# Small products, clears and loads around the stages of a two-layer hybrid decoder trunk

### What is the reference?

```python
for layer in range(DEPTH):                                # 2
    h = rms_norm(x, norm1_w[layer])                       # (256, 1024)
    p_ssm = h @ wl[:, c1:c2]                              # its last 8 columns: dt
    ...
    x = x + merged @ w_out[layer]
    h2 = rms_norm(x, norm2_w[layer])
    x = x + (swiglu(h2, ...) if layer % 2 == 0 else moe_swiglu(h2, router, ...))
return rms_norm(x, final_norm_w)

def moe_swiglu(x, router, wg, wu, wd):
    logits = x @ router                                   # (256, 8)
    top_v, top_i = lax.top_k(logits, 2)
    gates = ...                                           # softmax of the two, spread over 8
    for e in range(8):
        out = out + gates[..., e:e+1] * swiglu(x, wg[e], wu[e], wd[e])
```

### What was edited?

- The products with eight columns (dt in both layers, the router) are made in pairs: each has 64 rows of output and a 128 by 64 stationary piece, so there are 64 of them where there were 32. The router's loop goes over channels outside, tokens inside.
- The scaling of x in a norm is done in two halves of 512 columns, each with its own signal; TensorE turns the first half without the second.
- x comes in by one DMA instead of two.
- The clears for the first expert are put ahead of the router's result on VectorE.
- ScalarE runs a sigmoid on one column ahead of the experts.
- TensorE's gather waits for the first two of four one-hot products; the first expert product waits for the first half of the low part of the rows only, the third quarter for the second half.
- VectorE reads the fullest count after the first one-hot products and not after the experts.
- In layer 0 two quarters of gate rows are moved behind the four head pairs of the first core stage.

```diff
@@ -201,7 +201,7 @@
-PER = dict(sumsq=2, rstd=2, xn=2, hT=4,
+PER = dict(sumsq=2, rstd=2, xn=4, hT=4,
            dt_raw=1, dt_na=1, dt_exp=1, dt_u=1, dt_ln=1, a_exp=1, dt_done=2, a_bcast=2, cs_sb=1, cs_exp=1,
@@ -542,16 +542,19 @@
             if n == 0:
-                eng.wait_ge(sem(f"xin{tt}"), 16)
+                eng.wait_ge(sem("xin"), 16)
             elif n % 2:
-        def overflow(eng, experts):
+        def rows_of_fullest(eng):
             eng.wait_ge(sem("e_flag"), 1)
-            most = eng.value_load(flag[0:1, 0:1], min_val=0, max_val=T)
+            return eng.value_load(flag[0:1, 0:1], min_val=0, max_val=T)
+
+        def overflow(eng, experts, most):
+
             with eng.If(most > P):
@@ -573,8 +576,9 @@
                 for tt in range(TT):
-                    need(pe, "xn", n, tt + 1)
                     for j, b in enumerate(banks):
+                        if j % 2 == 0:
+                            need(pe, "xn", n, 2 * tt + j // 2 + 1)
                         for i in range(2):
@@ -670,14 +674,21 @@
+            def eight_columns(b, k, w):
+
+                for tt in range(TT):
+                    for p0 in (0, 64):
+                        t0 = tt * P + p0
+                        m = mm(b[p0:p0 + 64, 8 * tt:8 * tt + 8], hT[:, k, t0:t0 + 64], w[:, k, :],
+                               start=k == 0 and tt == 0, stop=k == KT - 1, skip_group_check=True)
+                return m
+
             def ssm(l):
                     need(pe, "hT", 2 * l, k // 2 + 1)
-                    for tt in range(TT):
-                        m = mm(b[:, 8 * tt:8 * tt + 8], hT[:, k, tt * P:(tt + 1) * P], wdt[:, k, :],
-                               start=k == 0 and tt == 0, stop=k == KT - 1, skip_group_check=True)
+                    m = eight_columns(b, k, wdt)
                 full(m, ("dt", l))
@@ -955,11 +966,13 @@
                         v_up_of(l)
-                    if tt == 0 and c in (1, 2):
+                    if l and tt == 0 and c in (1, 2):
                         gate_rows(l, 0, 1, (c + 1,))
                     gate_rows(l, 1, 1, (0,))
+                elif l == 0:
+                    gate_rows(l, 0, 1, (2, 3))
                 for g in range(2):
@@ -1227,11 +1240,9 @@
                 pe.wait_ge(sem("router"), 16)
-                for tt in range(TT):
-                    for k in range(KT):
-                        need(pe, "hT", 2 * DEPTH - 1, k // 2 + 1)
-                        m = mm(b[:, 8 * tt:8 * tt + 8], hT[:, k, tt * P:(tt + 1) * P], router[:, k, :],
-                               start=k == 0, stop=k == KT - 1)
+                for k in range(KT):
+                    need(pe, "hT", 2 * DEPTH - 1, k // 2 + 1)
+                    m = eight_columns(b, k, router)
                 full(m, ("route",))
@@ -1245,7 +1256,7 @@
-                pe.wait_ge(sem("m_onehot"), 4 * g + 4)
+                pe.wait_ge(sem("m_onehot"), 4 * g + 2)
                 for j in range(2):
@@ -1256,6 +1267,7 @@
                 pe.wait_ge(sem("m_xf"), 2 * g + 2)
+                pe.wait_ge(sem("m_onehot"), 4 * g + 4)
                 for tt in range(TT):
@@ -1299,8 +1311,8 @@
                             hi, lo = ring(i)
-                            if q == 0 and kind == "g" and ch == 0:
-                                pe.wait_ge(sem("m_xl"), 2 * (e + p) + 2)
+                            if q in (0, 2) and kind == "g" and ch == 0:
+                                pe.wait_ge(sem("m_xl"), 2 * (e + p) + 1 + q // 2)
                             if q == 0 and kind == "g" and ch >= 2:
@@ -1346,7 +1358,7 @@
             experts(0)
-            overflow(pe, experts)
+            overflow(pe, experts, rows_of_fullest(pe))
@@ -1388,8 +1400,7 @@
-            for tt in range(TT):
-                sp.dma_start(X[:, tt, :], t["x"][0, tt * P:(tt + 1) * P, :]).then_inc(sem(f"xin{tt}"), 16)
+            sp.dma_start(X, t["x"][0].rearrange("(t p) d -> p t d", p=P)).then_inc(sem("xin"), 16)
             sp.dma_start(const[:, 0:FIRST_CONSTS], t["const"][:, 0:FIRST_CONSTS])\
@@ -1451,7 +1462,7 @@
             experts(0)
-            overflow(sp, experts)
+            overflow(sp, experts, rows_of_fullest(sp))
             for tt in range(TT):
@@ -1482,7 +1493,9 @@
                     need(act, "rstd", n, tt + 1)
-                    up(mul(xn[:, tt, :], X[:, tt, :], rs[:, tt:tt + 1]), "xn")
+                    for half in range(2):
+                        ws = slice(half * W, (half + 1) * W)
+                        up(mul(xn[:, tt, ws], X[:, tt, ws], rs[:, tt:tt + 1]), "xn")
@@ -1839,8 +1852,9 @@
             up(A(ex, ex, ACT.Exp), "topexp")
+            A(ecs[:, 0:1], cst("neghalf"), ACT.Sigmoid)
             experts(0)
-            overflow(act, experts)
+            overflow(act, experts, rows_of_fullest(act))
@@ -2346,6 +2360,7 @@
                     up(V.memset(a[:, :, N_EXP:], 0.0), "dve_step")
+                zeros()
                 up(V.tensor_copy(lg, bank(dve, ("route",))[:, 0:16]), "lg")
@@ -2380,6 +2395,13 @@
                 up(V.tensor_copy(flag[:, :], flagf[:, 0:1]), "e_flag")
+
+            def zeros():
+
+                up(V.memset(plain(e_PT[:, 1, :]), 0.0), "m_zero")
+                up(V.memset(e_gs[:, 1:2], 0.0), "m_zero")
+                up(V.memset(psum[4][:, :], 0.0), "dve_step")
+                up(V.memset(psum[5][:, :], 0.0), "m_zero")
@@ -2453,11 +2475,10 @@
-                up(V.memset(plain(e_PT[:, 1, :]), 0.0), "m_zero")
-                up(V.memset(e_gs[:, 1:2], 0.0), "m_zero")
-                up(V.memset(psum[4][:, :], 0.0), "dve_step")
-                up(V.memset(psum[5][:, :], 0.0), "m_zero")
+                    zeros()
                 onehot(9 * p, 0, 0)
+                if p == 0:
+                    most.append(rows_of_fullest(dve))
                 scaled(9 * p)
@@ -2480,7 +2501,6 @@
             dve.wait_ge(sem("pcol"), 16)
-            x_ready(dve, 0, 0)
             x_ready(dve, 0, 1)
@@ -2497,8 +2517,9 @@
                     route()
+            most = []
             experts(0)
-            overflow(dve, experts)
+            overflow(dve, experts, most[0])
             dve.wait_ge(sem("finw"), 16)

```

### Where does the old version spend its time?

The page is one execution under the profiler, slowest core; times in us unless marked ns, Lnnn a source line. Parts: engine busy times, 40 slices in busy tenths (PEclk is TensorE's granted clock), DMA queues, the critical chain, the costliest instruction groups (busy, mean ns, idle before and its releaser), DMA issues.

```text
span 2039.4 us, 32968 instructions
## 1 busy us (share of the span) xinstructions
PE 1932.7 (95%) x12612; PEld 1645.6 (81%) x12612; DVE 1602.3 (79%) x1928; ACT 1225.4 (60%) x1448; POOL 37.6 (2%) x58
## 2 busy tenths in 40 slices
PE   7998989899999998899799999999999999999996
PEld 7986878699989887787688787887878878788785
DVE  5768566565548787656499998999989999899996
ACT  5545244444446452244377787777877778787774
POOL 0000000000000010000000000000000000000000
PEclk9999989999989999989799999999999999999998
DMA  7443017355444431145199998999989999899992
GB/s 252 144 166 120 29 49 260 124 197 176 145 153 136 156 126 60 44 170 201 50 367 361 338 371 308 374 358 340 370 310 371 351 345 379 304 370 350 345 372 106
DMA packets 212856, 486.80 MB, mean 239 GB/s; under 512 B 10544, under 2 KB 14768, under 8 KB 212560
## 3 DMA queue, kind: packets, MB, share of 16 engines
q1 hardware_dynamic: 207952, 481.14, 65.1%
q10 hardware_dynamic: 4736, 3.40, 0.6%
HBM read 483.46 MB, written 1.05 MB: 238 GB/s over the span
## 4 chain that ended last, share of the span: by engine, by line
PE 78%; DVE 11%; issue 5%; ACT 4%; POOL 1%; DMA 0%; DVEq 0%; SPq 0%; ACTq 0%; POOLq 0%
PE bank L1321 9%; PE bank L1323 9%; PE bank L1322 9%; PE bank L1314 4%; PE bank L1316 4%; PE bank L1315 4%; PE bank L623 2%; PE bank L941 2%; PE bank L624 2%; PE bank L625 2%; PE bank L1200 2%; PE bank L1203 2%; PE bank L1202 2%; DVE split L2472 2%; PE bank L1252 2%
## 5 line engine op out<-in xcount | busy, mean ns | idle before, releaser
L2472 DVE TENSOR_TENSOR split<-slab,split 128x1024 fp32r<-128x1024 f32 x672 | 799.2, 1220 | 48.5 <-ACT split L1808 28.5
L1808 ACT CAST split<-slab 128x1024 fp32r<-128x1024 f32 x672 | 696.9, 1050 | 153.5 <-PE bank L1323 94.0
L1321 PE MATMUL bank<-split 128*128 128x512 f32 x896 | 356.6, 398 | 13.2 <-DVE split L2472 13.2
L1323 PE MATMUL bank<-split 128*128 128x512 f32 x896 | 350.7, 391 | 0.0
L1322 PE MATMUL bank<-split 128*128 128x512 f32 x896 | 349.5, 390 | 0.0
L2161 DVE TENSOR_TENSOR split<-slab,split 128x1024 fp32r<-128x1024 f32 x122 | 148.3, 1223 | 129.8 <-ACT split L1689 128.9
L1689 ACT CAST split<-slab 128x1024 fp32r<-128x1024 f32 x122 | 126.9, 1048 | 162.9 <-PE bank L1203 61.1
L1321 PEld LDWEIGHTS bank<-split 128*128 128x128 f32 x896 | 168.7, 188 | 51.2 <-DVE split L2472 17.6
L1323 PEld LDWEIGHTS bank<-split 128*128 128x128 f32 x896 | 168.5, 188 | 36.7
L1322 PEld LDWEIGHTS bank<-split 128*128 128x128 f32 x896 | 168.9, 188 | 33.3
L1500 ACT CAST slab_r<-slab 128x1024 fp32r<-128x1024 f32 x116 | 120.6, 1052 | 114.3 <-PE bank L612 69.8
(11 more groups left out here) (349 smaller groups left out, 3177.9 us busy)
## 6 DMA issues: line engine op xcount, KB each, us to landing
slab<-in_moe_wg SPq DMA_DIRECT2D x112, 1024.0 KB, 7.2
slab<-in_moe_wu SPq DMA_DIRECT2D x112, 1024.0 KB, 7.4
slab<-in_moe_wd SPq DMA_DIRECT2D x112, 1024.0 KB, 7.1
slab<-in_w_in SPq DMA_DIRECT2D x32, 2048.0 KB, 8.2
slab<-in_w_branch SPq DMA_DIRECT2D x6, 2048.0 KB, 8.9
slab<-in_ffn_wg SPq DMA_DIRECT2D x5, 2048.0 KB, 7.9
slab<-in_ffn_wu SPq DMA_DIRECT2D x5, 2048.0 KB, 7.7
slab<-in_ffn_wd SPq DMA_DIRECT2D x5, 2048.0 KB, 7.9
```

Source lines behind the costliest of these rows:

```text
L1321: mm(out[:, :], e_xh[:, par, kt, :], hi[:, ws], start=kt == 0, stop=False)
L1323: m = mm(out[:, :], e_xh[:, par, kt, :], lo[:, ws], start=False, stop=kt == KT - 1)
L1808: up(copy(ring(i)[0], e_raw[h % RAW][:, (i % 2) * QUARTER:(i % 2 + 1) * QUARTER]), "m_hi")
L2472: up(TTo(lo, e_raw[h % RAW][:, (i % 2) * QUARTER:(i % 2 + 1) * QUARTER], plain(hi), ALU.subtract), "m_lo")
```

### How long did it take before?

| what | value |
| --- | --- |
| time, median of 3 runs | 2036.34 us (2035.37 to 2040.27) |
| profiled execution, its own time | 2041.21 us |
| its span in the trace | 2039.4 us |
| busy: TensorE, weight loads, VectorE, ScalarE, GpSimd | 95%, 81%, 79%, 60%, 2% of the span |
| chain that ended last: TensorE, VectorE, issue, ScalarE, GpSimd | 78%, 11%, 5%, 4%, 1% |
| granted TensorE clock, mean | 0.976 of full |

### Did it help?

Change in run time: -1.0%.

The changed kernel took 2018.76 us in the median of four runs (2013.28 to 2020.62), where the kernel before took 2037.49 us beside it: 18.7 us less between the medians. The ratio of the runs is 0.9897, 95% interval 0.9877 to 0.9916, which is about 21 us or 1%. Nine runs in all, five of them taken later, lie between 2013.28 and 2024.27 us.

A forecast was written before the change was run, and what follows sets the result against it. The prediction took TensorE's large products to fill nearly all of the run, with the change acting in the gaps between norms and products. Its terms summed to 14 us, less 2 us for the clock, giving 2024.3 us, range 2018 to 2031.

The forecast's parts named there:

- the main mechanism: In the gaps between norms and large products, one engine waits for the next; time removed there counts in full.
- its 2 us off for the clock: TensorE, with less to do, keeps the low clock into work that now runs at full; 2 us taken off the gain.
- dt and router, 7.2 us for three places: Eight-column products: 64 at an estimated 0.064 us each, 4.1 us in all, save about 2.4 us three times.
- Scaling in two halves: In four norms TensorE starts about 0.5 us earlier because scaling is done in halves: 2 us.
- Clears, a shorter wait for the one-hot products and an earlier table load in routing: Routing: clears leave the chain, 1.3 us; waiting for two one-hot products, 0.5 us; 1.28 us table load into ScalarE's idle time.
- VectorE's late read of the count: At the end, the read lies on the chain; 1.5 us counted of 2.76 us of issue behind it.
- One x transfer instead of two: At the start, the root waits for constants queued behind x; one transfer gives 0.4 us.
- Gate rows moved behind the head pairs: Layer 0's core: the gate rows move between stretches where VectorE is the limit, so they gain nothing.
- The strongest way to the other side: Low-clock products keep 0.2 us whatever their columns; 64 take 12.8 us, three times 6.4 us more, 2048 us; slower given 0.02.

### Why was the prediction right or wrong?

The direction and the main mechanism were right: the change acts where one engine waits for the next, and shorter waits there are the main cause of the gain, 14.5 of the 19.5 us between the mean times. About half of them is the small products: with the pairs of 64 rows alone the kernel took 0.9927 of the time before, with all but the pairs 0.9960, and with each pair made twice, so that the products took their old time, 1.0001. The 14.5 us are at equal time at the low clock, in nine runs; the forecast's terms, without its 2 us off for the clock, summed to 14 us. The measured gain, 18.7 us between the medians and about 21 us by the first ratio (16 us by the five later runs), was larger than the 12 us forecast; 0.9897 of 2036.34 us is 2015.4 us, below the range of 2018 to 2031 us.

The step that failed is the clock's: "I take off 2 us, since TensorE, with less to do, will keep the low clock into work that now runs at full." It took the clock as a small cost of the change. The runs showed the other sign, and that the clock moves the time by more than that from one execution to the next. Behind the core of each layer lies a stretch of about 17 us at the low clock, worth 6.7 us, in some executions and not in others: the unedited changed kernel took 121.30 us from the end of layer 1's core to the end of the merge in one profile and 127.98 us in another. The kernel before spent 65 to 110 us at the low clock in 52 runs, 91 in the mean, the changed kernel 64 to 93 us in nine, 78.5 in the mean; the 12.6 us between the means are worth 5 us at 0.40 us each. With the 14.5 us that makes the 19.5 us between the mean times. Some 3 of the 12.6 us are the dt products' own shorter time in layer 1 (10.3 to 7.2 us, all at the low clock). How much of the rest is the draw and how much the change is not settled: beside the five later runs of the changed kernel, which spent 81 us at the low clock, the kernel before spent 84 us in nine runs, which leaves 1.4 us of time and not 5.

Term by term:

- dt and router, 7.2 us for three places: right. One product takes 0.056 us (3.59 us for 64) where 0.064 was estimated. Layer 1's stage is 3.10 us shorter, the one with the router 2.7 us, layer 0's 1.7 us in the first profile. In layer 0, 1.3 us of what the start had gained go again before the core: ScalarE comes to its first split and waits for the weights until 16.98 us. The sum had no such wait.
- The cost that was named, a low clock kept longer, shows in the whole change: the routing behind the router takes 15.16 us with products of 128 rows and 16.11 to 16.51 us with the pairs, and the gather, TensorE's next products there, 5.28 us and 6.24 to 6.65 us. With the pairs alone it does not show: routing 18.18 us for 18.61 us before, the gather 5.17 us for 5.60 us.
- Scaling in two halves, so that TensorE starts earlier in four norms, 2 us: 0.4 to 0.9 us. The first hT (the norm's turned result) comes 0.1 to 0.4 us earlier at the start (13.06 to 13.32 us against 13.43 us with one x transfer and whole tiles), 0.24 us in layer 1's first norm, 0.2 to 0.4 us in its second, and 0.18 us later in layer 0's second norm. Two halves take 1.34 us on ScalarE where the whole took 1.15 us, and in layer 0's second norm the first split of the dense weights comes behind them.
- Clears, a shorter wait for the one-hot products and an earlier table load in routing, 3.1 us: 3.45 us with products of 128 rows (18.61 to 15.16 us), with 2.8 us less of it at the low clock, and 2.1 to 2.5 us with the pairs. The load itself is 1.28 us in either trace, and the split of the expert weights no longer waits behind it. The Trainium skill's page "ScalarE: Activation LUTs", section "What ACT_TABLE_LOAD costs", gives 1283 ns for the load, and the trace agrees.
- VectorE's late read of the count, 1.5 us: 0.8 to 1.0 us for the last stage. Only the read itself went; the 2.76 us of issue behind it are 2.91 us now, so they were not the read's.
- One x transfer instead of two, 0.4 us: 2.5 us. The time to issue a transfer is about that (0.87 us for two, 0.46 us for one); what the constants behind it gained was left out. With x in one transfer alone GpSimd's root began at 7.40 us instead of 9.91 us, since the constants were there before it.
- Gate rows moved behind the head pairs, nothing: 1.2 to 1.4 us in the core of layer 0 (72.68 and 72.39 us, 73.83 us with them put back), with 3.4 us at the low clock gone. VectorE is the limit there, as the forecast had it (busy 3.87 of the 4.00 us from 198 us on in the kernel before), but TensorE's clock behind its wait was left out. With products of 128 rows the same place of the gate rows left these 3.4 us where they were and the core at 75.13 us, so the gain is shown beside the pairs only, and why the low clock goes is open.

That 14 us came so near to 14.5 us is in part luck: the x transfer and the gate rows were some 3.4 us too low, the halves and the late read some 1.9 us too high, and the 1.3 us lost to the weights were not in the sum.

The strongest way to the other side, that a product keeps its 0.2 us whatever its columns, did not come: it took 0.056 us.

### What carries over to other kernels?

Take the time at the low clock out before a change of one per cent is judged: plot the span of every run against its granted clock, and compare at equal clock, since the time at the low clock alone moves one and the same program by up to 18 us (45 us of it between the runs of the kernel before, 0.40 us each). Compare stages cut at the same instructions, and profile the same program twice before a difference in a stage that the change doesn't touch is explained. A small product with few moving columns can cost its weight load: in the kernel before the router's loads were busy for 6.36 of its 6.42 us. Narrower stationary pieces on separate halves of the output were cheaper here by about half; which of the two does it was not tried.

### What did the runs show of the hardware?

- One program, one stage, the same start (844.7 us) and the same TensorE busy time (19.5 of 22 us) had a granted clock of 1.00 in one execution and 0.66 in the other. What the clock does there isn't decided by the program alone.
- Two products with 64 stationary columns on the two halves of the output take 0.110 us together at the low clock (twice 3.52 us over 64, dt of layer 1), one with 128 columns 0.207 us (6.63 us over 32, the same place before), for the same rows of output and moving columns. The Trainium skill's page "TensorEngine Tiling (Array Packing)", section "Key Properties", states that different tiles can execute LdWeights and Matmul in parallel; the trace agrees as far as the pair is the cheaper one.
- Merging two transfers of x let the small transfer of constants behind them be seen at least 2.5 us earlier (the root that waited for them began at 7.40 us instead of 9.91 us), with the bytes unchanged.
